# Two input tensors loaded in two transfers each, 120 rows and 8 rows, in an eight-core transformer block

## The edit

Each of the two loads is cut by rows: 120 rows and 8 rows, with a semaphore for each part. The readers wait for both.

```diff
+ROWS15 = 120
...
-        x_in = sem("x_in")
+        x_in, memf_in2, key_in2 = sem("x_in"), sem("memf_in2"), sem("key_in2")
...
                 if u == FIRST["out"] + 4:
-                    sp.dma_start(memf[:, :, :], mem_f).then_inc(memf_in, 16)
+
+                    sp.dma_start(memf[0:ROWS15], mem_f[0:ROWS15]).then_inc(memf_in, 16)
+                    sp.dma_start(memf[ROWS15:P], mem_f[ROWS15:P]).then_inc(memf_in2, 16)
                 if u == FIRST["o"] + 8:
 
                     sp.wait_ge(sc_ps, 8)
-                    sp.dma_start(keyf[:, :, :], keys).then_inc(key_in, 16)
+                    sp.dma_start(keyf[0:ROWS15], keys[0:ROWS15]).then_inc(key_in, 16)
+                    sp.dma_start(keyf[ROWS15:P], keys[ROWS15:P]).then_inc(key_in2, 16)
...
                 if c == 0:
                     pe.wait_ge(memf_in, 16)
+                    pe.wait_ge(memf_in2, 16)
...
                     pe.wait_ge(key_in, 16)
+                    pe.wait_ge(key_in2, 16)
```

## What the kernel has to compute

```python
def memory_cross_attention(h, mem, g_q, g_mem, w_q, w_kv, w_o):   # mem (1, 256, 2048)
    n = rmsnorm(h, g_q); m = rmsnorm(mem, g_mem)
    q = (n @ w_q).reshape(...); kv = m @ w_kv
    k, v = kv[..., :D_MODEL].reshape(...), kv[..., D_MODEL:].reshape(...)
    scores = jnp.einsum('bshd,bmhd->bhsm', q, k) * (XATTN_HEAD_DIM ** -0.5)
    ...
def peer_retrieve(n, w_query, sub_keys):                          # sub_keys (8, 2, 128, 128)
    q = (n @ w_query).reshape(T, PEER_HEADS, 2, PEER_HALF)
    s = jnp.einsum('thpc,hpkc->thpk', q, sub_keys)
    ...   # top 16 of each half, then top 16 of the sums: 128 experts per token
def peer_experts(n, idx, gates, u_table, v_table):
    a = gelu(einsum('td,thkd->thk', n, take(u_table, idx))) * gates
    return einsum('thk,thkd->td', a, take(v_table, idx))          # rows of 8 KB
```

## Where the time went without the edit

| | before |
|---|---|
| median of 3 runs | 791.41 us (791.28 to 792.11) |
| the profiled execution | 789.52 us |
| span of its slowest core (core 6) | 787.6 us |
| spans of its eight cores | 782.0 to 787.6 us |
| moved by the slowest core's transfers | 257.03 MB, mean 326 GB/s |
| TensorE busy, VectorE busy | 606.8 us (77%), 308.1 us (39%) |
| w_raw transfers in the chain that ended last | 28% of the span |
| raw_slots transfers (peer_v rows) in that chain | 13% |
| mem_f, issue to landing | 36.7 us |
| keys, issue to landing | 28.4 us |
| a weight unit, issue to landing | 34.1 us, median of 120 |

### Its profile

One profiled execution on the slowest core, in us unless ns is written; L12 is line 12 of the kernel. 1 busy time (PEld: TensorE's weight loads), 2 busy tenths in 40 slices (PEclk: granted clock), 3 DMA queues, 4 the chain that ended last, 5 costly groups with the idle time before them and its releaser, 6 DMA issues.

```text
span 787.6 us, 7732 instructions; the slowest of 8 cores (782.0 to 787.6 us)
## 1 busy us (share of the span) xinstructions
PE 606.8 (77%) x2844; PEld 314.4 (40%) x2844; DVE 308.1 (39%) x810; ACT 185.4 (24%) x491; POOL 205.4 (26%) x137
## 2 busy tenths in 40 slices
PE   3999969788799999978868555465640799978876
PEld 1544523333356654433325444354540733322211
DVE  2011010111012110111658998679999852322201
ACT  0110100111112001002204999940870100000001
POOL 3000000000000000000224468749486245433310
PEclk9999988999999999999976755565575799999998
DMA  8999999999999999999999999999999779999992
GB/s 278 336 341 347 332 338 347 343 337 337 340 343 345 338 333 344 342 339 327 344 342 333 341 330 341 346 337 323 339 322 352 263 243 344 340 339 332 335 334 86
DMA packets 37064, 257.03 MB, mean 326 GB/s; under 512 B 5379, under 2 KB 5507, under 8 KB 6019
## 3 DMA queue, kind: packets, MB, share of 16 engines
q1 hardware_dynamic: 18514, 132.29, 49.6%
q0 software_dynamic: 18432, 123.99, 46.2%
q10 hardware_dynamic: 80, 0.26, 0.2%
HBM read 266.24 MB, written 0.52 MB: 339 GB/s over the span
## 4 chain that ended last, share of the span: by engine, by line
DMA 42%; PE 33%; DVE 12%; ACT 11%; issue 2%; SPq 0%; POOLq 0%; ACTq 0%
DMA w_raw<-weights 28%; DMA raw_slots<-peer_v,v_idx 13%; PE ps_g L929 9%; PE ps_g L915 7%; DVE raw_slots L841 6%; PE ps_g L1159 5%; ACT dist L480 5%; ACT ob L487 3%; DVE ps_x L709 2%; PE ps_t L939 2%; DVE z_slot L841 2%; PE ps_x L989 2%; ACT oa L483 2%; PE ps_s L969 2%; PE ps_t L1124 1%
## 5 line engine op out<-in xcount | busy, mean ns | idle before, releaser
L929 PE MATMUL ps_g<-w_raw,op 128*64 128x512 f32 x512 | 125.1, 615 | 28.7 <-DMA w_raw<-weights 27.4
L318 POOL DMA_INDIRECT z_slot<-peer_u,idx x18 | 33.7, 1871 | 404.7 <-DVE idx L693 371.4
L841 DVE SCALAR_TENSOR_TENSOR raw_slots<-raw_slots,n 128x2048 f32<-128x2048 f32 x41 | 93.2, 2293 | 7.8 <-DMA raw_slots<-peer_u,idx 7.7
L318 POOL DMA_INDIRECT raw_slots<-peer_u,idx x41 | 83.6, 2040 | 16.3 <-issue 12.1
L1159 PE MATMUL ps_g<-raw_slots,foldc 128*64 128x512 f32 x320 | 74.8, 600 | 14.9 <-DMA raw_slots<-peer_v,v_idx 14.7
L929 PEld LDWEIGHTS ps_g<-w_raw,op 128*64 128x64 f32 x512 | 33.9, 139 | 88.9 <-issue 51.1
L915 PE MATMUL ps_g<-w_raw,xg 128*128 128x512 f32 x128 | 59.1, 622 | 12.2 <-DMA w_raw<-weights 12.2
L323 POOL DMA_INDIRECT raw_slots<-peer_v,v_idx x40 | 45.9, 1147 | 69.8 <-PE ps_g L1159 52.1
L939 PEld LDWEIGHTS ps_t<-cst,ysb 128*128 128x128 f32 x304 | 37.6, 194 | 33.2 <-issue 30.8
L825 DVE SCALAR_TENSOR_TENSOR ps_x<-iota,ab,ps_x 128x128 f32<-128x128 f32 x64 | 18.6, 353 | 78.7 <-PE ps_x L1130 78.7
L361 ACT ACTIVATE ysb<-ps_g 128x512 f32<-128x512 f32 x20 | 11.9, 597 | 153.8 <-PE ps_g L929 153.8
(11 more groups left out here) (195 smaller groups left out, 776.9 us busy)
## 6 DMA issues: line engine op xcount, KB each, us to landing
w_raw<-weights SPq DMA_DIRECT2D x120, 1024.0 KB, 34.1
memf<-mem_f SPq DMA_DIRECT2D x1, 2048.0 KB, 36.7
x_fm<-x_win SPq DMA_DIRECT2D x1, 1024.0 KB, 7.3
poolw<-pool_w SPq DMA_DIRECT2D x1, 1024.0 KB, 28.1
keyf<-keys SPq DMA_DIRECT2D x1, 1024.0 KB, 28.4
raw_slots<-peer_u,idx POOLq DMA_INDIRECT x41, 25.4
raw_slots<-peer_v,v_idx POOLq DMA_INDIRECT x40, 23.2
z_slot<-peer_u,idx POOLq DMA_INDIRECT x18, 21.2
```

The lines of the kernel that those rows point to most:

```text
L318: pool.indirect_dma_start(slot[n % SLOTS], None, peer_u, bass.IndirectOffsetOnAxis(ap=idx[:, i, k:k + 1], axis=0)).then_inc(rows_in[n % SL ...
L841: dve.scalar_tensor_tensor(rows, rows, 1.0, n3[:, :], ALU.mult, ALU.mult, accum_out=dots[:, i, k:k + 1]).then_inc(dot_ok, 1)
L929: ins = pe.matmul(bank[half, :], a, w, start=j == 0 and n < 2, stop=last and n >= 2)
```

## A guess before measuring

The DMA stream was taken to bound the kernel up to the query stage. Weights up to 9 us sooner would shrink later idle DMA of 9 us, somewhat over half counted: 5.4 us, giving 786.0 us, between 782.0 and 792.2.

## Timing with the edit

The edit cost 1.1% of the run time.

The change made the kernel slower: 799.71 us median (795.46 to 803.79, 7 runs) against 792.11 us (7 runs) for the kernel before, a ratio of 1.0114 with a 95% interval of 1.0091 to 1.0138. The medians are 7.6 us apart; by the ratio it is 9.0 us.

The account below looks back on a forecast made before the run.

Parts of the forecast that it names:

- 128 rows are dealt eight to an engine, and 120 rows leave the last engine out: Loads of mem_f and the keys: the last engine is spared 0.19 MB, a sixteenth of 3 MB; the 8 rows go elsewhere.
- the gain of 9.3 us: Weight stream: 0.19 MB spared at 21 GB/s; if the last engine lags, weights land up to 9 us sooner near 400 us.
- the loss of 1.2 us: If the laggard takes extra rows: one row of each tensor, 24 KB at 21 GB/s, adds 1.2 us.
- The dearest case that I priced: Laggard among engines taking the extra rows: 1.2 us plus two issues under 1 us, 793.2 us; slower by over 0.2%: 0.11.
- One engine is some 11 us behind, and it may be the last one: Weight stream: bytes moved ahead of the awaited unit grow from 2.2 to 3.9 MB (11.5 us), so one engine carries more.
- the instruction queues burden one engine: DMA engines: instruction queues can be the laggard's extra load; 0.3% of 16 engines' span is 38 us of one engine.
- Up to the query stage the DMA stream bounds the kernel: Until the query stage: engines busy 0.99 of the time at 333 to 337 GB/s, TensorE waiting for weight units.
- discounted a gain for the later stages: After the weights: u rows stay bound by total traffic, so somewhat over half of 9 us idle DMA counts, 5.4 us.

## Review

### Why the prediction was wrong

**The main cause.** Cut by rows, the loads themselves run at about half speed: a 16 KB piece of mem_f took 1246 ns where it took 611 in one transfer of 128 rows (core 2), and the engines that carried it are those of the weight stream. While mem_f passed, a core's engines had a DMA share of 1.05 (a piece counts where it starts, so a short window can pass 1) and moved 227 GB/s, then 131 GB/s at 0.95, where they had moved 337 and 345 before. Where the keys were due it was 236 GB/s for 352. The weight stream sets the pace, so the weights were used up 10.0 us later (424.6 us for 414.6 on that core) and the core ended 10.2 us later.

**That it hangs on the rows, and not on the cut itself.** Cut in two by columns, so that each transfer keeps its 128 rows, the kernel took 791.16 us, as before (791.34 beside it). Cut into eight transfers of 16 neighbouring rows it took 798.67 us, and with the same eight in the order 0, 2, 1, 3, 4, 6, 5, 7 it took 804.67 us, where the kernel before took 792.31: the order is worth 5.0 us. Only the rows in flight together differ between these two. Put into every seventh row of the buffer, the eight took 795.69 us, and into every eighth 799.99 us; the reads are the same, and a piece of mem_f took 1056 to 1157 ns (medians of the cores) with the first and 1181 to 1338 with the second. So where the engines write at the same time matters. That they hinder each other there, at shared ports, is argued from this and fits it; no trace here shows a port.

The Trainium skill's page SBUF — State Buffer (Door 1: The DMA port swizzle) says that rows share a port in groups of four, and that within each half of 64 rows the group 32 rows on has the same port. By its table, as an estimate, blocks 0 and 2 of 16 rows (rows 0 to 15 and 32 to 47) share four ports and blocks 0 and 1 share none; the slower order is the one that puts blocks 0 and 2 side by side, so the runs agree. The Trainium skill's page DMA: Bandwidth & Descriptors (Where 436 GB/s comes from) has 435 GB/s for 16 ports; if each of 15 engines takes eight neighbouring rows, they stand on 8 ports, which by that figure and the other page's table is an estimate of 218 GB/s, and the trace has 227. Which engine wrote which row no trace here shows.

**128 rows are dealt eight to an engine, and 120 rows leave the last engine out.** This supposition, on which I based the forecast, looked only at how many rows an engine gets. The step that failed is the one behind it: I took each engine's rate as unchanged, 21 GB/s, when the rows are dealt in another way. Both terms of the sum rested on that rate, the gain of 9.3 us for a last engine spared 0.19 MB and the loss of 1.2 us for one more row of each tensor, to which I added under 1 us for two issues. What the runs show in its place is that a piece takes twice the time (1246 ns for 611) and that the kernel loses some 9 us. The dearest case that I priced was 793.2 us; 799.71 were measured.

**One engine is some 11 us behind, and it may be the last one.** I had read this from the bytes that had moved beyond what the awaited weight unit needs, 2.2 MB at 176 us and 3.9 MB at 357 us. The working stands (2.2 MB are nearer 6.6 us than the 6 that I wrote), but the gain built on it did not appear. On one core weight unit 104 arrived after 118.8 MB before (336 GB/s x 353.6 us) and after 119.5 MB in the kernel after (328 x 364.2). Had the last engine been both spared and the laggard, less than before should have moved by then. The slowdown blurs this, so it does not prove that no engine lags; that stays open. That the instruction queues burden one engine was never shown.

**Up to the query stage the DMA stream bounds the kernel.** Right, and the reason why the loss counts in full: a loss of 2.0 MB near 110 us, 5.8 us at 340 GB/s, came out as 6.1 us where the score matmuls on mem_f start. The chain of work that ended last kept what the weight stage had lost: 10.0 us there, 10.2 us at the end. I had discounted a gain for the later stages; a loss was not discounted.

**The 8 rows.** With the 8 rows of mem_f left out of the change the kernel took 798.26 us against 799.71, and up to 130 us its cores had lost some 1.7 MB against 2.3 MB. The 120 rows are the larger part.

**What stays open.** Sixteen neighbouring rows and every eighth row took the same time (798.67 and 799.99 us) although I expected the first to be clearly slower; the pieces of mem_f were longer with the first, 1419 ns for 1226 by the median core, but the time does not show it. Engines that are not in step write different blocks at one moment, which would blunt the difference; this is argued, not shown. In the reordered run the reads were reordered too, and no run reorders the writes alone. The two orders, and the steps of seven and eight rows, were measured on different chips, with one profiled execution each. In the stage of the keys every cut by rows lost some 1.1 to 1.3 MB from 300 to 360 us whatever the layout, so what the ports have to do with it there is open. Of the 3.9 us between the delay at the score matmuls and at the last weights, the windows from 324 to 360 us (317 GB/s for 344, 1.0 MB or 2.9 us) account for most.

### What to carry to other kernels

When a stream of transfers is what bounds a kernel, keep each one 128 rows wide and, if it must be cut, cut it by columns. Here a cut by rows doubled the time of the cut transfer's own pieces, and with them the engines of the whole stream fell from 337 to 227 GB/s while it passed, at a DMA share that stayed near 1. So read the GB/s beside the share, in windows of some 8 us where the transfer passes, and not its issue, its size or the time over the whole span. And before shifting load from one engine to another, price what the new dealing does to each engine's rate, not only its bytes.

### What the runs showed that I had not expected

- The order of eight transfers that have the same rows and bytes was worth 5.0 us (798.67 us where the kernel before took 791.34, and 804.67 where it took 792.31).
- After a dip the engines of a core move more than the usual 340 GB/s, 364 GB/s for 8 us and 382 GB/s for 12 us, and still don't catch up: they had lost 2.0 MB by 124 us.
- The pieces of the weights that passed beside mem_f were hardly slower (309 and 314 ns by the median), while those of mem_f took twice as long.
- A busy share tells nothing of such a loss: 1.05 at 227 GB/s, 1.00 at 337 GB/s.
